# Five engines of a two-layer trunk take the words of their order tables in another order

## The chip, the cores and the metric

The program runs on all 8 cores of one Trainium2 chip at once, one launch. A time is the device time in microseconds (us) of the slowest core; lower is better. Each core has TensorE (PE, matrix products and transposes), VectorE (DVE), ScalarE (ACT), GpSimd (POOL), and SyncE (SP), which here only issues transfers from memory.

## What is computed

```python
h = rms_norm(x, norm_0) @ w_in_0              # 1024 tokens x 1024 -> q,k,v of 8 A heads, 8 B heads, forget logits, gate
A: softmax(q k^T * d**-0.5 + rel_bias[clipped distance])  over own chunk of 64 and the 8 before it
B: softmax(q k^T * d**-0.5 + cum[t] - cum[s]), s <= t,  cum = cumsum(log_sigmoid(f_logit + f_bias))
x = x + (concat(A, B) * silu(gate)) @ w_out_0
h = rms_norm(x, norm_1) @ w_in_1              # q of 16 heads, k and v of 2 heads, gate
C: rotary positions, own chunk and the one before, a sink per head
x = x + (C * silu(gate)) @ w_out_1
out = rms_norm(x, norm_f)                     # all float32
```

## The kernel before

Each core gives 128 tokens of the output. They need layer 1 for those tokens and keys of 64 tokens before them, and layer 0's keys and values for what these may see. So every core computes keys and values of layer 0 over (nearly) the whole sequence and queries only for its own.

Every float32 operand of a large product is split in two parts that TensorE can take at full rate: `hi`, a rounded copy, and `lo`, what the rounding left. Three matmuls stand for one product (hi by hi, hi by lo, lo by hi). The weights come in blocks of 1 MB, each in two halves of 512 KB. Of block n, half h: the transfers are the word `load.n` on SyncE's queue (landing in the tiles WRAW, or WRRAW for the output projections), `hi.n.h` is the rounded copy on ScalarE (`act_split`, L613), and `lo.n.h` is the subtraction on GpSimd, in a few cases of the later blocks on VectorE (`split_lo`, L618). A group of TensorE that reads the half waits for its `lo`.

Layer 0 goes in four windows w of four heads (kinds B, A, B, A). Block 4w holds values, 4w+1 queries, 4w+2 keys, 4w+3 gates; blocks 16 to 19 are the output projection, 20 to 28 layer 1's input projection (KV, then Q1 and G1 in turns), 29 to 32 its output projection. Blocks lie in few slots, so a `load` waits for the last group that reads what was there.

The words of the order tables:

- `V.w.i`, `K.w.i`, `Q.w.i`, `G.w.i` (values, keys, queries, gates of window w, part i), `O.i.j.ks`, `KV`, `Q1`, `G1`, `O1`: a group of 24 matmuls (fewer for a part of the rows) into one of three banks J, in two halves `:a` and `:b` on TensorE; the same word on ScalarE and VectorE takes the result out of the bank (for keys: ScalarE writes `hi` into KX at L761, VectorE multiplies by the norm's factor before it at L811 and writes `lo` after it at L815).
- `scores.w.s` (L1041, into banks S), `rows.w.s` on VectorE (L1117, bias and row extreme into L, it frees the bank S), `exp.w.s` on ScalarE (L1085), `probs.w.s` (TensorE transposes L into banks T at L973; ScalarE and VectorE copy them into PT as hi and lo, L978 and L982), `values.w.s` (L1065, into PV), `added` (VectorE sums PV's halves, L1136) and `fold` (two small matmuls of TensorE, L1079), `gated.w.s` (division and gate, L1159). There are six steps s a window.
- `y.i.ks`: transposes of gated results for the output projection, through the same two banks T, into yTF (i = 1) and yTP (i = 0). `scores1`, `exp1`, `probs1`, `values1`, `y1`, `rot` (rotary queries or keys) are the same in layer 1; `norm1.i` the transposes of its normed input.
- `bias`, `halo`, `gates`, `residual`, `table`, `pads`, `square`: other transfers; `cumulate`: running sums of the forget logits.

Every engine takes its words strictly in the order of its table, written out by hand as a string: TENSOR_ORDER, SCALAR_ORDER, VECTOR_ORDER, GPSIMD_ORDER, SYNC_ORDER. `stages()` turns words into items, and each item waits on counting semaphores. Two rules of the words matter below. A transpose group may write a bank T only when VectorE has emptied the use before the last. A group may write its bank J only when the third group before it is out.

Of the kernel before, what the change touches and what calls it, by code (L numbers as in the profile page):

```python
# [158 lines left out]
probs.0.4 Q.1.1:b fold.0.3 Q.1.0:a Q.1.0:b K.1.1:a K.1.1:b K.1.0:a K.1.0:b K.1.3:a probs.0.5 values.0.4 scores.1.0
K.1.3:b K.1.2:a K.1.2:b scores.1.1 G.1.0:a scores.1.2 fold.0.4 G.1.0:b values.0.5 G.1.1:a fold.0.5 probs.1.0 G.1.1:b  # L160
V.2.6:a V.2.6:b V.2.2:a V.2.2:b values.1.0 scores.1.3 V.2.3:a V.2.3:b probs.1.1 fold.1.0 V.2.7:a V.2.7:b probs.1.2
V.2.5:a V.2.5:b values.1.1 scores.1.4 V.2.1:a scores.1.5 fold.1.1 V.2.1:b V.2.0:a V.2.0:b V.2.4:a probs.1.3 values.1.2
V.2.4:b Q.2.0:a fold.1.2 Q.2.0:b Q.2.1:a values.1.3 Q.2.1:b probs.1.4 fold.1.3 K.2.1:a K.2.1:b K.2.0:a K.2.0:b K.2.3:a
K.2.3:b values.1.4 scores.2.0 probs.1.5 fold.1.4 K.2.2:a K.2.2:b G.2.1:a values.1.5 G.2.1:b scores.2.1 probs.2.0
fold.1.5 V.3.2:a V.3.2:b G.2.0:a scores.2.2 probs.2.1 values.2.0 scores.2.3 fold.2.0 G.2.0:b V.3.4:a V.3.4:b
scores.2.4 probs.2.2 values.2.1 V.3.7:a V.3.7:b probs.2.3 fold.2.1 scores.2.5 values.2.2 V.3.6:a fold.2.2 V.3.6:b
V.3.3:a V.3.3:b values.2.3 probs.2.4 V.3.5:a V.3.5:b Q.3.0:a fold.2.3 probs.2.5 Q.3.0:b K.3.0:a values.2.4 K.3.0:b
K.3.1:a fold.2.4 K.3.1:b Q.3.1:a values.2.5 Q.3.1:b scores.3.0 K.3.3:a K.3.3:b fold.2.5 scores.3.1 probs.3.0 K.3.2:a
# [5 lines left out]
rot.1 G1.0.1:a G1.0.1:b norm1.0 Q1.1.1:a Q1.1.1:b KV.0.0:a KV.0.0:b rot.2 G1.1.1:a G1.1.1:b Q1.2.1:a rot.3 Q1.2.1:b
scores1.0 scores1.1 rot.4 scores1.2 scores1.3 probs1.0 Q1.3.1:a Q1.3.1:b probs1.1 values1.0 G1.2.1:a rot.5 scores1.4
probs1.2 scores1.5 values1.1 G1.2.1:b probs1.3 probs1.4 values1.2 G1.3.1:a values1.3 scores1.6 scores1.7 y1.0123
probs1.5 values1.4 G1.3.1:b O1.0.1.0123:a O1.0.1.0123:b values1.5 probs1.6 probs1.7 O1.1.1.0123:a values1.6 y1.45
O1.1.1.0123:b values1.7 O1.0.1.45:a O1.0.1.45:b y1.67 O1.1.1.45:a O1.1.1.45:b O1.0.1.67:a O1.0.1.67:b O1.1.1.67:a
# [6 lines left out]
first.hi.4 first.hi.5 first.square.0 first.square.1 first.root.0 first.root.1 first.square.2 first.square.3 first.hi.6
first.hi.7 V.0.6 hi.1.0 first.root.2 hi.1.1 V.0.7 first.square.4 first.square.5 V.0.0 first.root.3 first.square.6
first.square.7 first.root.4 hi.2.0 V.0.1 V.0.2 V.0.3 hi.2.1 roots.0 roots.1 V.0.4 V.0.5 hi.3.0 Q.0.0 hi.3.1 Q.0.1 exps
logs roots.2 hi.4.1 K.0.0 K.0.1 hi.4.0 K.0.2 K.0.3 G.0.0 exp.0.0 G.0.1 probs.0.0 exp.0.1 exp.0.2 V.1.7 V.1.4 probs.0.1
hi.5.0 hi.6.0 probs.0.2 exp.0.3 exp.0.4 V.1.5 hi.5.1 hi.6.1 probs.0.3 V.1.2 V.1.6 V.1.3 probs.0.4 Q.1.1 Q.1.0 exp.0.5
# [1636 lines left out]
```

## Time and profile before

| | us |
|---|---|
| median of three runs | 389.69 |
| lowest run | 389.28 |
| the profiled execution, its own time | 391.21 |
| its span, slowest core (core 0) | 389.4 |
| its span, fastest core (core 6) | 382.6 |

The span reaches from a core's first to its last instruction; 1.8 us of the profiled time lie around it. Three executions are few, and the difference between the profiled one and the median is 1.5 us. Core 0 and core 7 are the two slowest, with 389.4 and 388.5 us; the next has 386.5 us. All cores run the same program on data of the same size.

### The profile page before, as it was taken

The numbers are of one execution on the slowest core, as the hardware profiler recorded it, in microseconds if no ns is written. First come the engines' busy times: TensorE is split into PE (matmuls) and PEld (weight loads), VectorE is DVE, ScalarE is ACT, GpSimd is POOL, SyncE is SP. The second block draws the span as 40 slices with busy tenths as digits, with TensorE's granted clock in tenths as the row PEclk, the third lists the DMA queues.
The fourth block names the chain that finished last, engine by engine and source line by source line (L and its number), as shares of the span: only waits on it lengthen the run. The fifth ranks groups of instructions, "written<-read, shape, count | busy, mean of one in ns | idle before, by whom it ended". The sixth has DMA issues, their size and how long they took to land.

```text
span 389.4 us, 6879 instructions; the slowest of 8 cores (382.6 to 389.4 us)
## 1 busy us (share of the span) xinstructions
PE 366.0 (94%) x2534; PEld 342.1 (88%) x2534; DVE 230.1 (59%) x615; ACT 221.3 (57%) x438; POOL 157.0 (40%) x126
## 2 busy tenths in 40 slices
...
GB/s 180 326 331 321 274 0 5 181 191 182 6 147 128 23 108 137 2 0 186 187 2 130 116 147 29 113 38 154 236 190 117 242 2 293 249 225 235 124 68 54
DMA packets 20625, 55.26 MB, mean 142 GB/s; under 512 B 5600, under 2 KB 7648, under 8 KB 20592
## 3 DMA queue, kind: packets, MB, share of 16 engines
...
HBM read 53.47 MB, written 0.56 MB: 139 GB/s over the span
## 4 chain that ended last, share of the span: by engine, by line
PE 57%; DVE 13%; DMA 11%; ACT 10%; issue 5%; SPq 3%; POOL 0%; DVEq 0%; ACTq 0%; POOLq 0%
PE J L707 38%; PE S L1041 6%; PE PV L1065 5%; PE T L973 5%; DMA WRAW<-in_w_in 5%; DMA XN<-in_x_rows 5%; DVE KX L815 2%; ACT QX L768 2%; DVE QX L828 2%; ACT KX L761 2%; DMA WRRAW<-in_w_out 2%; ACT W L613 2%; SPq L1636 1%; DVE J L811 1%; PE PV L1079 1%
## 5 line engine op out<-in xcount | busy, mean ns | idle before, releaser
L618 POOL TENSOR_TENSOR W<-WRAW,W 128x1024 fp32r<-128x1024 f32 x45 | 109.0, 2442 | 94.6 <-ACT W L613 93.9
L707 PE MATMUL J<-W,hT 128*128 128x256 f32 x912 | 120.0, 288 | 0.0
L707 PEld LDWEIGHTS J<-W,hT 128*128 128x128 f32 x912 | 114.1, 194 | 0.6 <-DVE hT L1585 0.2
L707 PE MATMUL J<-hT,W 128*128 128x512 f32 (+2 forms) x576 | 100.3, 330 | 0.4 <-DVE QX L828 0.3
L707 PEld LDWEIGHTS J<-hT,W 128*128 128x128 f32 x576 | 88.4, 189 | 8.5 <-DVE QX L828 1.3
L613 ACT ACTIVATE W<-WRAW 128x1024 fp32r<-128x1024 f32 x48 | 49.8, 1054 | 8.1 <-DMA WRAW<-in_w_in 8.0
L978 ACT ACTIVATE PT<-T 128x512 fp32r<-128x512 f32 (+2 forms) x56 | 24.6, 486 | 29.7 <-PE T L973 24.3
L982 DVE TENSOR_TENSOR PT<-T,PT 128x512 fp32r<-128x512 f32 (+2 forms) x56 | 28.6, 547 | 17.4 <-ACT PT L978 17.3
L761 ACT ACTIVATE KX<-J 64x512 fp32r<-64x512 f32 (+1 forms) x32 | 16.8, 524 | 33.7 <-DVE J L811 33.5
L1212 POOL COPY BIAS_A<-farc 128x256 f32<-128x256 f32 x8 | 3.2, 396 | 78.6 <-DVE negm L1117 78.5
L1085 ACT ACTIVATE L<-L,negm 128x640 f32<-128x640 f32 (+2 forms) x24 | 23.2, 969 | 18.1 <-DVE negm L1117 18.0
L1041 PE MATMUL S<-KX,QX 128*128 128x512 f32 (+2 forms) x128 | 28.5, 356 | 5.2 <-DVE nmpart L1117 3.0
L815 DVE TENSOR_TENSOR KX<-J,KX 64x512 fp32r<-64x512 f32 (+1 forms) x32 | 19.4, 606 | 22.9 <-ACT KX L761 22.7
L618 POOL TENSOR_TENSOR WR<-WRRAW,WR 128x1024 fp32r<-128x1024 f32 x11 | 26.1, 2398 | 15.8 <-ACT WR L613 15.7
L1041 PEld LDWEIGHTS S<-KX,QX 128*128 128x128 f32 x128 | 21.7, 193 | 7.3 <-DVE nmpart L1117 3.2
L828 DVE TENSOR_TENSOR QX<-J,QX 64x128 fp32r<-64x128 f32 (+2 forms) x48 | 13.8, 287 | 18.1 <-ACT QX L768 17.5
L768 ACT ACTIVATE QX<-J 64x128 fp32r<-64x128 f32 (+2 forms) x48 | 13.0, 271 | 15.5 <-DVE J L821 15.0
L973 PE MATMUL T<-identR,L 128*128 128x128 f32 x152 | 20.7, 273 | 0.2 <-ACT L L1085 0.2
L613 ACT ACTIVATE WR<-WRRAW 128x1024 fp32r<-128x1024 f32 x16 | 16.5, 1052 | 2.7 <-DMA WRRAW<-in_w_out 2.7
L973 PEld LDWEIGHTS T<-identR,L 128*128 128x128 f32 x152 | 17.0, 142 | 0.9 <-ACT L L1085 0.5
L1215 POOL TENSOR_TENSOR BIAS_A<-SMALL,HK 128x384 f32<-128x384 f32 x12 | 9.9, 827 | 17.2 <-DMA HK<-in_ext_bias 17.2
L1065 PE MATMUL PV<-PT,VB 128*128 128x256 f32 (+1 forms) x120 | 16.1, 281 | 0.0
...
## 6 DMA issues: line engine op xcount, KB each, us to landing
WRAW<-in_w_in SPq DMA_DIRECT2D x48, 512.0 KB, 6.5
WRRAW<-in_w_out SPq DMA_DIRECT2D x16, 512.0 KB, 6.0
xt<-in_xt SPq DMA_DIRECT2D x8, 512.0 KB, 11.7
XN<-in_x_rows SPq DMA_DIRECT2D x8, 512.0 KB, 12.0
BIAS_B<-cum_forget SPq DMA_DIRECT2D x8, 512.0 KB, 6.6
...
```

Of the source, the lines that this page charges most:

```text
L613: nc.scalar.activation(parts[HI], raw, ACT.Copy).then_inc(s_wh[h], 1)
L618: eng.tensor_tensor(parts[LO], raw, parts[HI].bitcast(F32), ALU.subtract)\
L707: mm = nc.tensor.matmul(bank_of(gr)[:, 0:width(gr)], lhsT, rhs, start=(m == 0), stop=(m == per - 1))
L761: ins = nc.scalar.activation(KX[own(h), gr.i // 2 * 2 + h, token_range(gr)], j[own(h), 0:width(gr)], ACT.Copy)
L815: ins = nc.vector.tensor_tensor(KX[other(h), head, tok], j[own(h), 0:width(gr)], KX[own(h), head, tok].bitcast(F32), ALU.subtract)
L828: ins = nc.vector.tensor_tensor(lo[rows, :], j[own(h), tokens], hi[own(h), :].bitcast(F32), ALU.subtract)
L973: mm = nc.tensor.transpose(T[use % 2][:, P * n:P * n + P], source, ident)
L978: nc.scalar.activation(out_hi, columns, ACT.Copy).then_inc(s_hi, 1)
L982: nc.vector.tensor_tensor(out_lo, columns, hi.bitcast(F32), ALU.subtract).then_inc(s_lo, 1)
L1041: mm = nc.tensor.matmul(o, queries(head, hl, i), KX[:, head, P * (k0 + j0):P * (k0 + j0 + nj)], start=((head, hl) == products[0]), stop=(( ...
L1065: mm = nc.tensor.matmul(PV[:, 2 * HD * n:2 * HD * n + 2 * rows], values, PT[c % 2][:, :, P * t + HD * n:P * t + HD * n + rows], start=(j0 ...
L1085: nc.scalar.activation(L[:, s % 2, 0:P * nk], L[:, s % 2, 0:P * nk], ACT.Exp, bias=negm[:, b, 0:1], scale=-1.0, accum_out=rs[:, b, 0:1]).t ...
```

## The change

The five tables are replaced by five others with the same words. No instruction is added or removed, and which engine takes which `lo` stays as it was. One line of `group_sources` follows from it: the group `O.i.j.014567` waited for the transposes `y.i.4567` alone, since they came last; now `y.1.01` stands behind them, so it waits for the later of the two.

```diff
 SCALAR_ORDER = """
...
-exp.3.1 hi.16.0 hi.16.1 K.3.3 hi.17.1 K.3.2 G.3.1 hi.17.0 y.1.01 y.1.4567 hi.18.0 y.0.4567 y.0.01 exp.3.2 hi.18.1
-probs.3.1 G.3.0 exp.3.3 probs.3.2 hi.19.0 hi.20.0 probs.3.3 hi.19.1 exp.3.4 exp.3.5 hi.20.1 y.1.23 hi.21.0 hi.21.1
...
+K.3.3 hi.16.0 probs.3.0 K.3.2 hi.16.1 G.3.1 exp.3.1 hi.17.1 hi.17.0 y.1.4567 y.0.4567 hi.18.0 y.1.01 y.0.01 hi.18.1
+probs.3.1 hi.19.0 exp.3.2 probs.3.2 exp.3.3 G.3.0 probs.3.3 hi.19.1 hi.20.1 y.1.23 exp.3.4 hi.20.0 probs.3.4 exp.3.5
...
-hi.25.0 G1.0.1 norm1.0 square.0 rms.0 hi.25.1 hi.26.0 KV.0.0 hi.26.1 G1.1.1 rot.2 rot.3 hi.27.0 hi.27.1 hi.28.0 exp1.0
...
+hi.24.1 G1.0.1 hi.25.0 norm1.0 hi.25.1 square.0 hi.26.0 rms.0 hi.27.0 hi.26.1 KV.0.0 G1.1.1 rot.2 rot.3 hi.27.1
...
 TENSOR_ORDER = """
...
-K.3.2:b G.3.1:a G.3.1:b G.3.0:a G.3.0:b scores.3.2 y.1.01 y.1.4567 values.3.0 scores.3.3 y.0.4567 y.0.01
...
+G.3.1:a G.3.1:b scores.3.1 G.3.0:a scores.3.2 G.3.0:b y.1.4567 values.3.0 y.0.4567 scores.3.3 fold.3.0 y.1.01 y.0.01
...
 SYNC_ORDER = """
-x.0 pads square first.0 first.1 first.2 first.3 x.1 x.2 x.3 x.4 x.5 x.6 rows.0 rows.1 rows.2 rows.3 x.7 load.1 rows.4
...
+first.0 first.1 x.0 x.1 first.2 x.2 first.3 x.3 rows.0 x.4 x.5 x.6 rows.1 x.7 rows.2 rows.3 rows.4 rows.5 load.1
...
             elif gr.what == "O":
                 if gr.i == 0:
                     pe.wait_ge(s_blank, 1)
-                ks = LATE_K["O"] if gr.ks == LATE_K["O"] else (4, 5, 6, 7)
-                pe.wait_ge(s_lo, TUSE["y", gr.i, ks] + 1)
+                parts = [LATE_K["O"]] if gr.ks == LATE_K["O"] else [(0, 1), (4, 5, 6, 7)]
+                pe.wait_ge(s_lo, max(TUSE["y", gr.i, ks] for ks in parts) + 1)
```

On ScalarE at the end of layer 0's last window, before the change (KX are keys, WR_89, WR_83 and WR_84 are blocks 16, 17 and 18, SGF the gates `G.3.1`):

```order
L613 ACTIVATE WR_89<-WRRAW_97 128x1024 x2
L761 ACTIVATE KX<-J 64x352 x2
L613 ACTIVATE WR_83<-WRRAW_91 128x1024
L761 ACTIVATE KX<-J 64x352 x2
L777 ACTIVATE SGF<-J,rsh 128x256
L779 ACTIVATE SGF<-SGF,rsh 128x256
L613 ACTIVATE WR_83<-WRRAW_91 128x1024
L978 ACTIVATE yTF<-T 128x256
```

And after it, where every line of the kernel's body is numbered one lower:

```order
L760 ACTIVATE KX<-J 64x352 x2
L612 ACTIVATE WR_89<-WRRAW_97 128x1024
L977 ACTIVATE PT_131<-T 128x384
L977 ACTIVATE PT_132<-T 128x256
L760 ACTIVATE KX<-J 64x352 x2
L612 ACTIVATE WR_89<-WRRAW_97 128x1024
L776 ACTIVATE SGF<-J,rsh 128x256
L778 ACTIVATE SGF<-SGF,rsh 128x256
L1084 ACTIVATE L,rs<-L,negm 128x640
L612 ACTIVATE WR_83<-WRRAW_91 128x1024 x2
L977 ACTIVATE yTF<-T 128x512
```

The copy `hi.17.1`, which stood between the keys `K.3.3` and `K.3.2`, now stands behind `K.3.2`, the gates and an exponential.

On VectorE at the same place, before (BIAS_A2 is the bias of `rows.3.2`):

```order
L815 TENSOR_TENSOR KX_98<-J0,KX_98 64x352 x2
L618 TENSOR_TENSOR WR7_89<-WRRAW7_97,WR7_89 128x1024
L618 TENSOR_TENSOR WR1_83<-WRRAW1_91,WR1_83 128x1024
L1117 ISA L_127,nmpart_163<-S0,BIAS_A2_142 128x384
L1117 ISA nmpart_163 128x1
L1117 ISA L_127,negm_160<-S1,BIAS_A2_142,nmpart_163 128x256
L1117 ISA negm_160 128x1
L982 TENSOR_TENSOR yTF_52<-T0,yTF_52 128x256
```

And after:

```order
L617 TENSOR_TENSOR WR7_89<-WRRAW7_97,WR7_89 128x1024
L1116 ISA L_127,nmpart_163<-S0,BIAS_A2_142 128x384
L1116 ISA nmpart_163 128x1
L1116 ISA L_127,negm_160<-S1,BIAS_A2_142,nmpart_163 128x256
L1116 ISA negm_160 128x1
L617 TENSOR_TENSOR WR1_83<-WRRAW1_91,WR1_83 128x1024
L1135 TENSOR_REDUCE ysum_159<-PV 128x128
L981 TENSOR_TENSOR yTF_52<-T0,yTF_52 128x512
L981 TENSOR_TENSOR yTP_51<-T1,yTP_51 128x256
```

`rows.3.2` has moved ahead of the subtraction `lo.17.1`, and `y.1.4567` ahead of `y.1.01`.

On TensorE in window 1, before; `K.1.x` are the products of 352 columns, and the first row of 384 and 256 columns is `scores.1.0`:

```order
L707 MATMUL J<-hT_49,W_64 128x352 x60
L973 MATMUL T<-identR,L 128x128 x7
L1065 MATMUL PV<-PT_131,VB 128x256 x4
L1065 MATMUL PV<-PT_132,VB 128x256 x4
L1041 MATMUL S<-KX,QX 128x384 x2
L1041 MATMUL S<-KX,QX 128x256 x2
L707 MATMUL J<-hT_49,W_64 128x352 x36
```

And after:

```order
L706 MATMUL J<-hT_49,W_64 128x352 x48
L1064 MATMUL PV<-PT_131,VB 128x256 x4
L1064 MATMUL PV<-PT_132,VB 128x256 x4
L706 MATMUL J<-hT_49,W_64 128x352 x48
L1078 MATMUL PV<-foldI,ysum 128x64
L1040 MATMUL S<-KX,QX 128x384 x2
L1040 MATMUL S<-KX,QX 128x256 x2
```

All four key groups (96 matmuls) now come ahead of `scores.1.0`, where before 60 did.

## Rows read from the trace of the kernel before

**Rows 1.** Page, head and parts 1 and 4: span, busy shares, chain of waits.

```profile
span 389.4 us, 6879 instructions; the slowest of 8 cores (382.6 to 389.4 us)
...
PE 366.0 (94%) x2534; PEld 342.1 (88%) x2534; DVE 230.1 (59%) x615; ACT 221.3 (57%) x438; POOL 157.0 (40%) x126
...
PE 57%; DVE 13%; DMA 11%; ACT 10%; issue 5%; SPq 3%; POOL 0%; DVEq 0%; ACTq 0%; POOLq 0%
```

**Rows 2.** Spans and granted clock of two of the cores.

```profile
core 0: 389.4 us, clock 0.975
...
core 7: 388.5 us, clock 0.979
```

**Rows 3.** Timeline of core 0 around 280 us (start, length, engine, line, operation).

```profile
276.26 3.04 PE L707 MATMUL J<-W,hT 128*128 128x256 f32 x24
...
277.28 1.06 ACT L613 ACTIVATE WR<-WRRAW 128x1024 fp32r<-128x1024 f32 x1 [2.68 <-DMA WRRAW<-in_w_out]
278.36 0.93 ACT L761 ACTIVATE KX<-J 64x352 fp32r<-64x352 f32 x2
...
280.41 4.54 DVE L618 TENSOR_TENSOR WR<-WRRAW,WR 128x1024 fp32r<-128x1024 f32 x2
...
281.45 2.42 POOL L618 TENSOR_TENSOR WR<-WRRAW,WR 128x1024 fp32r<-128x1024 f32 x1 [5.19 <-ACT WR L613]
...
284.98 0.56 DVE L1117 CUSTOM_DVE_ANT_0 L<-S,BIAS_A 128x384 f32<-128x384 f32 x1
...
285.60 1.44 PE L1041 MATMUL S<-KX,QX 128*128 128x384 f32 x4 [3.05 <-DVE nmpart L1117]
```

**Rows 4.** Stretches of core 0: busy PE, PEld, DVE, ACT, POOL, granted clock, DMA.

```profile
284.00:288.00 4.00, 2.40 (x9) 2.00 (x10) 3.62 (x10) 0.43 (x2) 0.41 (x2) 0.59 0.97 173
288.00:292.00 4.00, 4.00 (x15) 3.23 (x14) 3.46 (x5) 1.87 (x4) 1.12 (x3) 0.56 0.46 166
...
sum 28.70, PE 24.32 PEld 21.31 DVE 20.45 ACT 17.08 POOL 9.10; mean PE 3.47 PEld 3.04 DVE 2.92 ACT 2.44 POOL 1.30
```

**Rows 5.** The same stretches on core 7.

```profile
284.00:288.00 4.00, 2.67 (x10) 1.84 (x11) 3.82 (x12) 1.05 (x3) 0.40 (x1) 0.82 1.02 267
288.00:292.00 4.00, 4.00 (x19) 3.32 (x18) 2.60 (x4) 2.12 (x5) 1.50 (x3) 0.75 0.64 216
...
sum 28.70, PE 25.56 PEld 22.42 DVE 21.49 ACT 18.15 POOL 11.00; mean PE 3.65 PEld 3.20 DVE 3.07 ACT 2.59 POOL 1.57
```

**Rows 6.** A whole subtraction on VectorE elsewhere, grouped by line and form.

```profile
L618 DVE TENSOR_TENSOR W<-WRAW,W 128x1024 fp32r<-128x1024 f32 x3 | 3.7, 1221 | 0.0
```

**Rows 7.** Who TensorE waited for, core 0, the `cumulate` word.

```profile
PE S L1441 <- DVE fe L1593: 0.6, 1, 0.6
```

**Rows 8.** TensorE of core 0 around 128 us.

```profile
128.09 0.83 PE L1041 MATMUL S<-KX,QX 128*128 128x384 f32 x4 [1.00 <-DVE KX L815]
```

**Rows 9.** TensorE of core 0 around 199 us.

```profile
199.05 0.86 PE L1065 MATMUL PV<-PT,VA 128*128 128x256 f32 x5 [0.80 <-DVE YTF L1159]
```

**Rows 10.** TensorE of core 0 around 347 us.

```profile
347.71 1.08 PE L1327 MATMUL S<-KX,QZ 128*128 128x128 f32 x8 [1.24 <-DVE KX L1315]
349.17 0.44 PE L973 MATMUL T<-identR,QR 128*128 128x128 f32 x2 [0.38 <-DVE QR L1265]
```

**Rows 11.** Stretches of core 0 at the start of layer 1's attention, columns as above.

```profile
348.00:352.00 4.00, 3.43 (x21) 3.09 (x20) 3.34 (x14) 3.18 (x9) 3.61 (x2) 0.70 1.07 331
352.00:356.00 4.00, 4.00 (x20) 4.00 (x20) 2.47 (x12) 3.92 (x11) 2.43 (x4) 0.50 0.95 367
```

**Rows 12.** ScalarE of core 0, copies of transposed exponentials in layer 1.

```profile
367.84 0.37 ACT L978 ACTIVATE PT<-T 128x256 fp32r<-128x256 f32 x1
```

**Rows 13.** VectorE of core 0, the same words.

```profile
369.32 0.40 DVE L982 TENSOR_TENSOR PT<-T,PT 128x256 fp32r<-128x256 f32 x1
```

**Rows 14.** Transfers issued at 279.33 us: name, count, size, us to landing.

```profile
WRRAW<-in_w_out SPq DMA_DIRECT2D x1, 512.0 KB, 4.6
```

**Rows 15.** Transfers issued around 348 us, same columns.

```profile
WRRAW<-in_w_out SPq DMA_DIRECT2D x3, 512.0 KB, 9.4
```

More of the change, by code:

```diff
@@ L159 @@
[L159 to L168, printed above, removed]
@@ L174 @@
[L174 to L178, printed above, removed]
```

126 lines of the change are left out of this document (70 added, 56 removed).

## The prediction, made before the changed kernel was run

> **What bounds the kernel now.** The page comes first: TensorE is busy in 94% of the slowest core's span and carries 57% of the chain that ended last, so the other engines cost time only where TensorE waits for them [rows 1]. The sum of those waits is what a new order can win. The spans come second: core 0 is the slowest with 389.4 us and core 7 next with 388.5, so a gain on core 0 alone is worth 0.9 us and then core 7 sets the time [rows 2]. Third come the waits of TensorE, longest first, and the timeline around the longest. That one is 3.05 us at 285.60, where `scores.3.3` waits for `rows.3.2` [rows 3]. The same rows tell how it comes about. ScalarE stood idle for 2.68 us at the copy `hi.17.1`, whose transfer landed at 277.28, with the keys `K.3.2` queued behind it (278.36). VectorE then ran the subtractions `lo.16.1` and `lo.17.1` from 280.41 for 4.54 us, with `rows.3.2` queued behind them (284.98). Fourth, the stretches: from 276 to 304.7 core 0 has TensorE busy for 24.32 of 28.70 us, so 4.38 idle, and the granted clock is 0.59 and 0.56 of full in two slices of 4 us, which loses (0.41 + 0.44) x 4 = 3.4 us more: 7.8 us in all [rows 4]. On core 7 it is 3.14 us idle and (0.18 + 0.25) x 4 = 1.7 of clock: 4.9 us [rows 5]. Full clock is 2.4 GHz, and such slices are part 1.2 GHz. The clock fell after a wait of 3 us. These 30 us are the one large loss that the change touches.
>
> **The parts of the change.** I go through the places in order of time. The sum is made on the profiled execution and on core 7, since that core will be the last if core 0 gains as much as I think; core 0 stands beside it.
>
> *Start.* The transfers of `pads` and `square` leave the head of SyncE's queue, and `roots.0` and `roots.1` move ahead. The first key group still needs block 2, whose transfer is queued behind the same megabytes as before, so I count nothing for all that. `cumulate` waits 0.6 us for VectorE's forget gates [rows 7]; VectorE now has those one group earlier. Gain 0.6, at worst 0.
>
> *Window 1.* `scores.1.0` waits 1.0 us for the low half of a key group that ended just before it [rows 8]. With all 96 key matmuls ahead, the group it waits for is one group older: 24 matmuls of 352 columns cover 1.0 us several times. The same move makes the last key group leave its bank late for `G.1.0`, which I bound at the wait removed. I take a gain of 0.6, between 0 and 1.0.
>
> *Window 2.* `values.1.4` waits 0.8 us for `gated.1.3` on VectorE [rows 9], which stood behind two evacuations and now stands ahead of `Q.2.0`. Gain 0.8, at worst 0.3, since the queries are then 0.4 us later and `K.2.0` asks for them.
>
> *Window 3 to output projection.* `hi.17.1` no longer stands ahead of `K.3.2`. ScalarE reaches it after `exp.3.1`, when its data has long landed, so the 2.68 us of idling goes, and `rows.3.2` is ahead of `lo.17.1`, so the wait of 3.05 us goes too. What is late next is `y.1.01` and the group behind it, `O.1.1.014567:a`, which now need `y.1.4567` and then `y.1.01` out of VectorE. From the end of `scores.3.1` the chain is: rows about 1.1 us, `exp.3.1` about 1.0, `hi.17.1` 1.06 [rows 3], `lo.17.1` 1.22 if nothing disturbs it [rows 6], then six short operations of VectorE (`added.3.0`, `y.1.4567`, `y.0.4567`, the gate, `gated.3.0`, `y.1.01`) of 0.4 to 0.6 us, with two queues to cross: 3.3. Together 7.7 us. TensorE has work for 6.1 meanwhile: one gate group of 24 matmuls (24 x 0.12 = 2.9, from 3.04 for 24 with the last one's tail [rows 3]), two score words of about 0.7, and 1.8 of transposes, values and fold. So 1.6 us of new waiting, in two pieces; bounds 1.0 and 2.5. Then the clock. If two short waits leave it alone, it is at full rate; if not, 1.7 us are lost again, the slices of core 7. I take half of that, 0.8. Core 7: 4.9 - 1.6 - 0.8 = 2.5 gained, between 0.7 and 3.9. Core 0: 7.8 - 1.6 - 0.8 - 0.9 = 4.5, the last 0.9 because its slices were worse, between 2.0 and 6.8.
>
> *Copies ahead in layer 1.* `hi.25.0` now stands ahead of `norm1.0` and `hi.27.0` ahead of `KV.0.0`: two copies of 1.06 us on ScalarE [rows 3] in the chain from `norm1.0` to the rotated keys, for which `scores1.0` waited 1.24 us already [rows 10]. It waits up to 1.9 more. Back comes the wait of 0.38 at `rot.4` [rows 10], since `Q1.3.1:a` now lies ahead of it. The granted clock was 0.70 and 0.50 there, a loss of (0.30 + 0.50) x 4 = 3.2 us [rows 11], and with a longer wait it should fall again. If ScalarE's spare time takes the copies up, and the clock holds, the place gains 1.9. Bounds: a gain of 1.9 and a loss of 1.5. I take a loss of 0.5.
>
> *Tail.* `values1.4` now follows `probs1.4` with only `y1.0123` and `probs1.5` between, some 0.65 us of transposes, where a whole gate group lay too. The copies that it waits for take 0.37 on ScalarE [rows 12] and 0.40 on VectorE [rows 13], with a crossing each: loss 0.4, between 0.1 and 1.0.
>
> *New ties.* `values.0.3`, `G.1.0`, `scores.2.0`, `probs.2.4` (behind `hi.14.0`) and `probs.3.2` (behind `hi.19.0`) stand with about a microsecond of slack or less by my count. I put 0.5 us on all of them, between 0 and 2.
>
> *Sum.* Core 7: -0.6 - 0.6 - 0.8 - 2.5 + 0.5 + 0.4 + 0.5 = -3.1, so 388.5 becomes 385.4. Core 0: -0.6 - 0.6 - 0.8 - 4.5 + 0.5 + 0.4 + 0.5 = -5.1, so 384.3. The slowest span goes from 389.4 to 385.4, by 4.0. The profiled execution had 391.21 in all, 1.5 above the median of 389.69; the median goes to 389.69 - 4.0 = **385.7 us**.
>
> **A rule to weigh.** On core 0 two subtractions of VectorE took 4.54 us, where one alone takes 1.22, and GpSimd's `lo.17.0` ran from 281.45 for 2.42 us beside the second [rows 3, 6]: that one took about 3.3, so 2.1 too much. The Trainium skill, page "SBUF — State Buffer", section "Who interferes with whom", says that a VectorE instruction with two inputs in SBUF contends with a GpSimd instruction that reads SBUF, and that the one that issues first holds the shared ports until it is done. The trace agrees with it; the sum above goes by 1.22, and by the rule it would be 2.1 us more if GpSimd is first (rival 2).
>
> **The rivals.**
>
> 1. *Every wait falls short and the clock holds.* Core 7 gains 0.6 + 1.0 + 0.8 + 3.3 + 1.9 and loses 0.3: 7.3, so the median is about 382.4, and with core 0's bound as low as 380. For it: the waits at 128 and 199 us did not cost the clock. Against it: `scores1.0` lost it after 1.24 us [rows 10, 11].
>
> 2. *The collision stays.* In the new order `hi.17.0` follows `hi.17.1` on ScalarE at once, and the subtraction of the first on GpSimd may begin before VectorE comes to `lo.17.1`, which now has `rows.3.2` ahead of it. Then `lo.17.1` takes 2.1 us longer, and all of it lies on the chain of 7.7 us: 385.7 + 2.1 = 387.8. By my count VectorE is first by 0.9 us, so this is less likely than not. It is this result that the rule of the Trainium skill's page named above would give.
>
> 3. *The gain is spent at the ties.* New waits of 1.0 us, the size of the one at 128 us [rows 8], at three or four of the tied places, or a clock that falls where it had not: 387.5 to 390, no change.
>
> 4. *Slower: a late transfer of block 19.* `hi.19.0` now stands ahead of `exp.3.2` on ScalarE, and `probs.3.2` on TensorE waits for that. Its transfer starts only when the last gate group has left the slot and took 4.6 us [rows 14]. With 4.6 it lands about when ScalarE gets to the copy. Others of this size, issued when the queue was full, took 9.4 [rows 15]. From about 5.5 us on, each microsecond more goes onto TensorE: at 9.4 it is 4.8 us more, and a wait that long costs 1.7 to 3.4 of clock on top. 385.7 + 6.5 to 8.2 = 392 to 394. Against it: fewer transfers are queued at that moment than in the long case.
>
> **How the numbers follow.** My forecast, 383.4 to 387.6 by its own bounds, has 0.43; the first rival (380 to 383.4) 0.25; the second 0.09 and the third 0.16 (387.6 to 390.5 together); the fourth 0.07. To leave out no more than 2 in 10 the range takes 380.8 to 391.0. Two per cent, which is about what a measurement of this kernel can tell from no change, is 7.8 us: faster than 381.9 has 0.2, from the lower half of the first rival and gains on core 7 that I have not seen; slower than 397.5 needs the fourth rival and a lost clock elsewhere, 0.05; the rest 0.75.
>
> **What would show it.** In the profile of the changed kernel: no idle time of ScalarE at `hi.17.1`; `lo.17.1` at about 1.2 us (3.3 under the second rival); a wait of 1 to 2.5 us at `y.1.01` and `O.1.1.014567:a` and none of 3 us at `scores.3.3`; the clock in the slices that follow; `scores1.0` waiting about 3 us; `scores.1.0` and `values.1.4` without a wait; `probs.3.2` with little. I am wrong if core 7 keeps its loss around 285 us, if the wait at `scores1.0` does not grow, or if the start moves by more than a microsecond, since the order of the first transfers is the part I have priced at nothing.

## The result: 378.2 us, 3% faster

The changed kernel takes 378.2 us (median of four runs, 377.52 to 378.4). Its ratio to the kernel before, measured beside it, is 0.9702 with a 95% interval of 0.9683 to 0.9722. I had forecast 385.7 with a range down to 380.8, so the direction was right and the size was not: the gain is 11.5 us between the medians and I had 4.0. Some executions of every kernel here ran slower with the cores of one die or both at a lower clock, and all ratios leave those out, so that s1_first below rests on two executions and the others on three or more.

The page of the kernel after; in the third line each digit is the granted clock of TensorE in one of 40 slices, in tenths:

```profile
span 376.6 us, 6879 instructions; the slowest of 8 cores (374.8 to 376.6 us)
...
PE 358.8 (95%) x2534; PEld 337.7 (90%) x2534; DVE 226.0 (60%) x615; ACT 220.8 (59%) x438; POOL 157.8 (42%) x126
...
PEclk9899999999999999999999999999999999999998
...
PE 77%; DVE 7%; DMA 6%; ACT 5%; issue 3%; SPq 1%; DVEq 0%; ACTq 0%
```

TensorE is busy for 7 us less than before on the page's core [rows 1], and for 6.8 less on core 7 (365.6 before), though it does the same work: its matmuls take longer in stretches at half clock. It carries 77% of the chain now, where it carried 57%. Between the second slice and the last none shows a lower clock. The spans:

```profile
core 0: 374.9 us, clock 0.988
...
core 7: 376.6 us, clock 0.992
```

Core 7 is 11.9 us faster and core 0 14.5 [rows 2]. The cores lie within 1.8 us of each other now, where they lay within 6.8.

Where the time went is read best between words that both orders have in common, with the same work between them. In us, from TensorE's timelines (core 0, then core 7; "first" is a core's first instruction):

| stretch | before | after | gain on core 7 | I had |
|---|---|---|---|---|
| first to `K.0.0:a` | 45.8, 46.1 | 45.6, 45.3 | 0.8 | 0 |
| to `G.0.0:a` | 24.0, 24.0 | 22.8, 22.8 | 1.2 | 0.6 |
| to `K.2.1:a` | 111.2, 112.1 | 109.7, 109.7 | 2.4 | 0.6 |
| to `O.0.0.014567:a` | 123.7, 121.5 | 116.0, 116.7 | 4.8 | 3.3 |
| to `norm1.0` | 28.6, 28.7 | 27.7, 27.7 | 1.0 | 0 |
| to `values1.7` | 42.7, 43.0 | 39.7, 40.9 | 2.1 | a loss of 0.9 |
| to the end | 13.3, 13.1 | 13.3, 13.5 | -0.4 | 0 |

The last column leaves out the 0.5 us that I put on new ties. Two long stretches of core 7 show how much of it is clock. The kernel before (columns as in rows 4):

```profile
276.00:305.00 29.00, 25.86 (x156) 22.64 (x155) 21.49 (x49) 18.15 (x32) 11.28 (x10) 0.94 0.62 176
...
346.00:360.00 14.00, 12.04 (x79) 11.54 (x80) 9.73 (x40) 10.99 (x30) 9.57 (x6) 0.76 0.65 221
```

and the kernel after:

```profile
276.00:305.00 29.00, 27.98 (x165) 24.28 (x164) 20.03 (x49) 18.16 (x37) 13.75 (x14) 1.00 0.66 200
...
346.00:360.00 14.00, 13.29 (x101) 12.22 (x101) 11.16 (x50) 13.07 (x37) 13.57 (x11) 1.00 0.50 142
```

A clock of 0.94 over 29 us is 1.7 us lost, and 0.76 over 14 us is 3.4. Both are 1.00 after. So up to 5.1 of the 11.9 us of core 7 are the clock, and I had counted on 0.9 of them (1.7 less the 0.8 I took as lost again). It is a bound: where TensorE would have waited anyway, a low clock costs nothing.

The last stretch but one has to be taken apart at `scores1.0`, since two things of opposite sign lie in it. From `norm1.0` to `scores1.0` core 7 takes 13.9 us before and 16.1 after, 2.2 more. From `scores1.0` to `values1.7` it takes 29.1 before and 24.9 after, 4.2 less. In the kernel before, the clock held there on cores 4 and 6 all the same, and they take 26.8 and 27.0 us; the other six take 27.0 to 29.1. Every core of the changed kernel takes 24.8 to 24.9. So some 2 us of that gain are waits of the old order, and the clock is worth up to 2.3 there, not 3.4.

The place at 277 us answers to rows 3. Core 7 of the kernel after, all engines:

```profile
274.40 1.99 ACT L612 ACTIVATE WR<-WRRAW 128x1024 fp32r<-128x1024 f32 x2
...
275.70 1.22 DVE L617 TENSOR_TENSOR WR<-WRRAW,WR 128x1024 fp32r<-128x1024 f32 x1
...
276.47 2.69 POOL L617 TENSOR_TENSOR WR<-WRRAW,WR 128x1024 fp32r<-128x1024 f32 x1 [5.97 <-ACT WR L612]
...
278.00 0.41 PE L972 MATMUL T<-identR,YTF 128*128 128x128 f32 x2 [0.25 <-DVE yTF L981]
...
279.40 1.42 PE L706 MATMUL J<-WR,yTF 128*128 128x512 f32 x5 [0.77 <-DVE yTF L981]
```

ScalarE takes `hi.17.1` and `hi.17.0` in a row (274.40), VectorE begins `lo.17.1` at 275.70 and GpSimd `lo.17.0` at 276.47, and `lo.17.1` takes 1.22 us. TensorE waits 0.25 us at `y.1.01` and 0.77 at `O.1.1.014567:a`; with the pauses between their matmuls that is 1.5 us more than the same words take without a wait. I had 1.6, so near that luck had a part: it is the difference of two sums of rounded durations. What was wrong at this place is the clock, which did not fall. The waits of TensorE that are left on core 7, leaving out the start:

```profile
PE T L972 <- DVE V L855: 1.6, 1, 1.6
...
PE S L1326 <- DVE KX L1314: 1.1, 1, 1.1
PE J L706 <- DVE yTF L981: 0.8, 1, 0.8
PE T L972 <- DVE PT L981: 0.7, 1, 0.7
```

The first two stand ahead of layer 1's attention: 1.6 us at `rot.3` and 1.1 at `scores1.0`, 2.7 in all, where my sum had 3.1. The wait at `scores1.0` itself did not grow; what came was put on `rot.3`, which had not waited before. On core 6 it is 3.0 in all, and on the other six 1.6 to 1.9. Cores 6 and 7 have more because ScalarE waited there for a transfer. On core 7 it was that of `hi.26.0`:

```profile
328.93 1.06 ACT L612 ACTIVATE W<-WRAW 128x1024 fp32r<-128x1024 f32 x1 [1.05 <-DMA WRAW<-in_w_in]
```

and on core 6 that of `hi.27.0`, for 1.32 us. The clock fell on no core.

### The profile page after: what moved, and what is told of

Same layout as the page of the kernel before. It is cut to its first block, busy times and chain, and to the rows that moved or that the text cites. A ratio compares the mean times of both kernels' runs of the same rounds, so it can differ in the third digit from the quotient of the medians.

```text
span 376.6 us, 6879 instructions; the slowest of 8 cores (374.8 to 376.6 us)
## 1 busy us (share of the span) xinstructions
PE 358.8 (95%) x2534; PEld 337.7 (90%) x2534; DVE 226.0 (60%) x615; ACT 220.8 (59%) x438; POOL 157.8 (42%) x126
## 4 chain that ended last, share of the span: by engine, by line
PE 77%; DVE 7%; DMA 6%; ACT 5%; issue 3%; SPq 1%; DVEq 0%; ACTq 0%
PE J L706 55%; PE PV L1064 5%; PE T L972 5%; DMA WRAW<-in_w_in 5%; PE S L1040 4%; DMA xt<-in_xt 2%; PE S L706 2%; PE T L706 2%; PE PV L1341 1%; PE PV L1078 1%; DVE PT L981 1%; DVE L L1116 1%; PE PV L706 1%; PE S L1326 1%; ACT PT L977 1%
## 5 line engine op out<-in xcount | busy, mean ns | idle before, releaser
L706 PE MATMUL J<-W,hT 128*128 128x256 f32 x912 | 118.0, 285 | 0.0
L706 PEld LDWEIGHTS J<-W,hT 128*128 128x128 f32 x912 | 112.2, 191 | 0.5 <-DVE hT L1584 0.2
L981 DVE TENSOR_TENSOR PT<-T,PT 128x512 fp32r<-128x512 f32 (+2 forms) x56 | 28.7, 548 | 15.5 <-ACT PT L977 15.5
L814 DVE TENSOR_TENSOR KX<-J,KX 64x512 fp32r<-64x512 f32 (+1 forms) x32 | 19.4, 606 | 21.2 <-ACT KX L760 21.0
L1040 PE MATMUL S<-KX,QX 128*128 128x512 f32 (+2 forms) x128 | 27.9, 350 | 0.0
L706 PE MATMUL J<-WVF,hT 128*128 128x264 f32 x72 | 11.0, 318 | 4.7 <-DVE hT L914 2.5
```

The source lines that it names most:

```text
L706: mm = nc.tensor.matmul(bank_of(gr)[:, 0:width(gr)], lhsT, rhs, start=(m == 0), stop=(m == per - 1))
L814: ins = nc.vector.tensor_tensor(KX[other(h), head, tok], j[own(h), 0:width(gr)], KX[own(h), head, tok].bitcast(F32), ALU.subtract)
L981: nc.vector.tensor_tensor(out_lo, columns, hi.bitcast(F32), ALU.subtract).then_inc(s_lo, 1)
L1040: mm = nc.tensor.matmul(o, queries(head, hl, i), KX[:, head, P * (k0 + j0):P * (k0 + j0 + nj)], start=((head, hl) == products[0]), stop=(( ...
```

## Experiments

The question is why the clock held, and what the parts of the new order are worth. Ratios are to the kernel before, measured beside it on the same chip, with 95% intervals. A difference between two variants is the difference of their ratios.

### Thirds of the change

Both orders share places at which every engine has done the same words. Cut there, the new order can stand in one part alone: up to `K.2.1` (s1_first), from there to `norm1.0` (s2_middle), and behind it (s3_layer1). In each, all five tables are old but for that part; of s3_layer1, for instance:

```diff
 TENSOR_ORDER
...
-scores1.0 scores1.1 rot.4 scores1.2 scores1.3 probs1.0 Q1.3.1:a Q1.3.1:b probs1.1 values1.0 G1.2.1:a rot.5 scores1.4
+scores1.0 scores1.1 Q1.3.1:a rot.4 scores1.2 probs1.0 Q1.3.1:b G1.2.1:a values1.0 scores1.3 probs1.1 rot.5 G1.2.1:b
...
```

> The kernel before with the new tables only up to the first key group of window 2 (all five engines cut at words where both orders have done the same work). Theory 1, the gain is the sum of local waits: TensorE's words reached this place 2.9 us (core 0) to 4.4 us (core 7) earlier in the new kernel, and the rest keeps its old waits, so 389.7 becomes 385.5 to 386.5. Theory 2, the stretches are coupled (transfers and the clock later depend on what comes before): the end moves by less than 1.5 us or more than 6.

Measured: 0.9908 (0.9886 to 0.9929), 3.6 us less, as theory 1 had it.

> The kernel before with the new tables only from window 2's second key group to the end of layer 0 (up to norm1.0). Theory 1: 5.8 us (core 7) to 8.7 us (core 0) less in this stretch, so 382 to 384. Theory 2: the wait around 285 us goes but the clock falls later instead, 385 or more.

Measured: 0.9906 (0.9872 to 0.9940), 3.7 us less, where theory 1 had 5.8 or more: a miss. From `G.3.1:a` to `O.0.0.014567:a` every core takes 25.9 us, as in the changed kernel, where the kernel before takes 27.9 to 31.3 (and has 0.6 us less work there, since `scores.3.1` comes earlier). In the end less came out than this says. Layer 1 kept its old order, and the clock fell there on six cores: from `scores1.0` to `values1.0` the cores take 6.8 to 12.2 us here, where those of the kernel before take 6.6 to 10.0, and the core with 12.2 sets the time. So the low clock of layer 1 cost the slowest core more here than before, in part as theory 2 had it.

> The kernel before with the new tables only from norm1.0 on (layer 1). Theory 1: 1.7 us (core 7) to 2.9 us (core 0) less, 387 to 388, with the clock held at 346 to 360 us although scores1.0 and rot.3 together wait about 3 us. Theory 2, the clock there held only since the stretch came earlier or after a cleaner layer 0: the longer wait costs about 2 us and the clock falls as before, 389.5 to 391.

Measured: 0.9919 (0.9897 to 0.9941), 3.2 us less, a little more than theory 1 had. The clock held in layer 1 on all eight cores, behind an old layer 0 in which it fell on all eight. From `scores1.0` to `values1.0` seven cores take 6.1 us, as in the changed kernel, and core 0 takes 7.1, with a wait of 0.76 for ScalarE. So the full clock of layer 1 does not need a clean layer 0; theory 2 falls.

The three ratios multiply to 0.9735, and the change has 0.9702. The thirds add up within their intervals, and each is worth about 1%.

### The old order in layer 1, and the copies

l1_old is the changed kernel with the old order of TensorE, ScalarE and VectorE between `scores1.0` and `probs1.1`; the copies ahead of `rot.3` stay new. The diff of TensorE is the one above, turned round.

> The changed kernel with the old order of TensorE, ScalarE and VectorE from scores1.0 to probs1.1 only (Q1.3.1 behind all four score words again). Theory A, the clock held because TensorE has gate and query groups between the score words: the old order brings back the low clock (0.5 to 0.8 in the two slices behind scores1.0) and 1.5 to 3 us, 380 to 381.5 where the changed kernel has 378.2. Theory B, the clock held because everything before was cleaner: it holds here too, and the time is 378 to 379.

Measured: 0.9799 (0.9727 to 0.9871), 3.8 us slower than the changed kernel's 0.9702; the two intervals just don't meet. TensorE of core 3:

```profile
339.37 1.08 PE L1326 MATMUL S<-KX,QZ 128*128 128x128 f32 x8 [1.11 <-DVE KX L1314]
340.83 0.44 PE L972 MATMUL T<-identR,QR 128*128 128x128 f32 x2 [0.38 <-DVE QR L1264]
341.46 1.94 PE L1326 MATMUL S<-KX,QZ 128*128 128x128 f32 x8 [0.19 <-DVE negm L1364]
```

After the wait of 1.11 us come 8 short matmuls, a wait, two transposes, a wait. The stretches of the same core (columns as in rows 4):

```profile
340.00:344.00 4.00, 3.43 (x19) 3.08 (x18) 3.93 (x13) 2.77 (x12) 3.48 (x2) 0.66 1.01 270
344.00:348.00 4.00, 4.00 (x21) 4.00 (x20) 2.26 (x12) 2.99 (x7) 1.70 (x1) 0.50 0.99 306
348.00:352.00 4.00, 4.00 (x36) 4.00 (x36) 2.54 (x9) 2.31 (x5) 4.00 (x5) 0.99 0.40 161
```

The clock is 0.66 and then 0.50, which is 1.2 GHz throughout, and 0.99 in the third. On core 6, with the same order and waits:

```profile
340.00:344.00 4.00, 4.00 (x36) 4.00 (x36) 3.89 (x14) 3.94 (x10) 1.47 (x3) 1.00 1.03 354
344.00:348.00 4.00, 4.00 (x36) 3.87 (x34) 2.60 (x10) 3.49 (x12) 4.00 (x2) 1.00 0.43 117
```

it held. It fell on six cores of eight and held on two. In the changed kernel, where `Q1.3.1:a` lies behind `scores1.1`, it held on all eight, with a wait of 0.5 to 1.8 us at `rot.3`, twelve projection matmuls and a wait of 1.1 or 1.2 us ahead of it. So the order behind `scores1.0` matters, as theory A has it. The other profiles bear this out, but not as a rule without exception. With the new order there the clock held on 24 cores of 24 in the changed kernel, s3_layer1 and hi14_only, and on 12 of 40 in the five variants of this text that brought a new wait close to it. With the old order it held on 17 of 64 in eight kernels, and 7 of those 17 are in one of them, sync_rest, with the same waits. That it is the projection matmuls between the waits which keep the clock is my reading; no run moved them alone.

The loss of l1_old is also not clock alone. From `scores1.0` to `values1.7` cores 5 and 6, whose clock held, take 27.0 us, the other six 28.3 to 29.7, and the changed kernel 24.9. So the old order costs 2.1 us in waits (0.38 and 0.19 of them in the rows above, 0.7 later on), and the low clock 1.3 to 2.7 on top.

The Trainium skill, page "TensorE: Matmul & The Clock Gate", section "What's actually happening", says that the lower clock is the default and that activity releases it. The rows agree with the second half: on core 3 TensorE is busy for all of 344 to 348 at 1.2 GHz, and the slice behind has a clock of 0.99. They do not tell core 3 from core 6.

copies_late is the changed kernel with ScalarE's old order from `hi.25.0` to `rot.3`:

```diff
-hi.24.1 G1.0.1 hi.25.0 norm1.0 hi.25.1 square.0 hi.26.0 rms.0 hi.27.0 hi.26.1 KV.0.0 G1.1.1 rot.2 rot.3 hi.27.1
+hi.24.1 hi.25.0 G1.0.1 norm1.0 square.0 rms.0 hi.25.1 hi.26.0 KV.0.0 hi.26.1 G1.1.1 rot.2 rot.3 hi.27.0 hi.27.1
```

> The changed kernel with ScalarE's old order from hi.25.0 to rot.3, so that hi.25.0 and hi.27.0 no longer stand ahead of norm1.0 and KV.0.0. If those two copies cost the 1.9 us of my prediction, norm1.0 to scores1.0 goes from 14.9 to 16.3 us back to 13.9, and the time to 376.3 to 377.2. If ScalarE's spare time had taken them up, or block 27 comes late instead, it stays at 378.

Measured: 0.9782 (0.9742 to 0.9823), 3.1 us slower than the change. One part of its premise was a misreading, in the prediction too: `hi.25.0` stood ahead of `norm1.0` before the change, and stands there in every variant. What the change put ahead of `KV.0.0` is `hi.27.0` and `hi.26.1`, still two copies. From `norm1.0` to `scores1.0` only core 6 came back to 13.9 us; the others take 14.2 to 17.8. TensorE of core 0:

```profile
337.58 1.08 PE L1326 MATMUL S<-KX,QZ 128*128 128x128 f32 x8 [1.25 <-DVE KX L1314]
340.06 2.90 PE L706 MATMUL J<-W,hT 128*128 128x256 f32 x12 [1.40 <-POOL W L617]
```

and GpSimd:

```profile
337.54 2.37 POOL L617 TENSOR_TENSOR W<-WRAW,W 128x1024 fp32r<-128x1024 f32 x1 [0.68 <-ACT W L612]
```

`scores1.0` waits 1.25 us, as before, but `Q1.3.1:a` behind it waits another 1.40 for GpSimd's `lo.27.0`, which began at 337.54 as `hi.27.0` came late. On this core and five others the clock fell behind these two waits: 12 matmuls took 2.90 us, where they take 1.6. It did not on cores 3 and 6. So the early copy is what lets `Q1.3.1:a` stand in its new place without a wait. Either half of this change, the copies or the place of `Q1.3.1`, loses 3 to 4 us without the other.

### Two words at 277 us

m17_both is the kernel before with the two moves that I had made the core of my sum; m17_act has the first line's move alone and m17_dve the second's.

```diff
 SCALAR_ORDER
-K.3.3 hi.17.1 K.3.2 G.3.1 hi.17.0
+K.3.3 K.3.2 G.3.1 hi.17.1 hi.17.0
 VECTOR_ORDER
-lo.16.1 lo.17.1 rows.3.2
+lo.16.1 rows.3.2 lo.17.1
```

> The kernel before with two words moved: the copy hi.17.1 on ScalarE behind K.3.2 and G.3.1, and rows.3.2 on VectorE ahead of lo.17.1. If these two carry the gain of window 3, the wait of 3 us at scores.3.3 goes and with it the low clock behind it: core 0 gains 5 to 6 us up to O.0.0.014567:a, core 7 about 3, and the time is 385.5 to 387. If the clock falls all the same, or lo.17.1 collides with lo.17.0 of GpSimd, the gain is 1 to 2 us and the time 388 to 389.

> The kernel before with one word moved: hi.17.1 on ScalarE behind K.3.2 and G.3.1. Theory ScalarE: its idle wait for the transfer was the cause, and this alone gives the 2 us of the two moves together (0.995 of before). Theory VectorE: rows.3.2 still stands behind lo.16.1 and lo.17.1, and lo.17.1 now begins later, so scores.3.3 waits as long or longer: 389.5 to 392, no gain or a loss.

> The kernel before with one word moved: rows.3.2 on VectorE ahead of lo.17.1. hi.17.1 still waits for its transfer ahead of K.3.2. scores.3.3 no longer waits 3 us, but lo.17.1 runs after rows.3.2 and so beside lo.17.0 of GpSimd, at 2.8 to 3.4 us, and y.0.4567 and O.0.1.014567 wait for what is behind it: 388.5 to 390, within 1 us of before. If VectorE's order had been the cause, 386.

Measured: both 0.9948 (0.9932 to 0.9964), ScalarE's alone 0.9889 (0.9843 to 0.9934), VectorE's alone 0.9969 (0.9941 to 0.9997). By the ratios one move gives more than the two, though their intervals just meet. I had expected nothing of it. From `G.3.1:a` to `O.0.0.014567:a` the cores take 25.1 to 25.7 us with ScalarE's move alone, 27.0 to 28.7 with both and 26.1 to 29.6 with VectorE's alone. VectorE in m17_act, core 3:

```profile
279.37 2.36 DVE L618 TENSOR_TENSOR WR<-WRRAW,WR 128x1024 fp32r<-128x1024 f32 x2
281.76 0.56 DVE L1117 CUSTOM_DVE_ANT_0 L<-S,BIAS_A 128x384 f32<-128x384 f32 x1
```

and its GpSimd:

```profile
281.36 2.61 POOL L618 TENSOR_TENSOR WR<-WRRAW,WR 128x1024 fp32r<-128x1024 f32 x1 [3.89 <-ACT WR L613]
```

The two subtractions take 2.36 us together. The second, `lo.17.1`, had begun at 280.51, 0.85 us ahead of GpSimd's, and is not slowed. `rows.3.2` is at 281.76, and TensorE waits 0.23 us for it. It is so on all eight cores, and the clock fell on none of them at this place. In m17_both VectorE does `rows.3.2` in between:

```profile
278.57 1.23 DVE L618 TENSOR_TENSOR WR<-WRRAW,WR 128x1024 fp32r<-128x1024 f32 x1
280.06 0.56 DVE L1117 CUSTOM_DVE_ANT_0 L<-S,BIAS_A 128x384 f32<-128x384 f32 x1 [0.26 <-PE S L1041]
...
281.18 2.85 DVE L618 TENSOR_TENSOR WR<-WRRAW,WR 128x1024 fp32r<-128x1024 f32 x1
```

GpSimd is first with its own:

```profile
280.57 2.38 POOL L618 TENSOR_TENSOR WR<-WRRAW,WR 128x1024 fp32r<-128x1024 f32 x1 [4.08 <-ACT WR L613]
```

and `lo.17.1` takes 2.85 us, with `y.0.4567` of TensorE behind it:

```profile
284.51 0.41 PE L973 MATMUL T<-identR,YTP 128*128 128x128 f32 x2 [2.55 <-DVE yTF L982]
```

The wait has only moved, from `scores.3.3` to `y.0.4567`. That is my second rival, in another kernel than the one I made it for. On all eight cores GpSimd is first by 0.6 us here and `lo.17.1` takes 2.8 to 2.9. In m17_dve GpSimd is first too, by 1.3 to 1.6 us, and `lo.17.1` takes 2.0 to 2.2. In the kernel before GpSimd was first by only 0.1 us, on all eight cores, and `lo.17.1` took 3.4. That ScalarE no longer stands idle ahead of `K.3.2` is common to m17_act and m17_both; what ScalarE's move alone has beyond it is that VectorE goes first.

### Which subtraction comes first

swap_only is the changed kernel with one pair of ScalarE's copies in the other order.

```diff
-rms.0 hi.27.0 hi.26.1 KV.0.0
+rms.0 hi.26.1 hi.27.0 KV.0.0
```

> The changed kernel with hi.26.1 ahead of hi.27.0 on ScalarE, one pair of words. Theory port: the order of these two copies decides which engine issues its subtraction first; lo.26.1 on GpSimd then begins 1.0 us earlier, just ahead of lo.25.1 on VectorE, which takes 3.3 us instead of 1.2, and KV.0.0 and rot.3 wait behind it: 2.5 us in one piece at rot.3, the clock falls on about half of the cores, 381 to 383. Theory copies, the loss in two_copies came from KV.0.0 and hi.27.0 changing places: lo.25.1 stays at 1.2 us and the time at 377.5 to 378.5.

Measured: 0.9798 (0.9780 to 0.9817), 3.7 us slower than the change, as the theory of the port had it; the clock fell on four cores of eight. First the changed kernel, core 0: VectorE's `lo.25.1`,

```profile
331.21 1.23 DVE L617 TENSOR_TENSOR W<-WRAW,W 128x1024 fp32r<-128x1024 f32 x1
```

GpSimd's `lo.26.1` and `lo.27.0`,

```profile
331.95 5.06 POOL L617 TENSOR_TENSOR W<-WRAW,W 128x1024 fp32r<-128x1024 f32 x2 [1.00 <-ACT W L612]
```

and TensorE at `rot.3` and `scores1.0`:

```profile
333.85 0.33 PE L972 MATMUL T<-identR,QR 128*128 128x128 f32 x1 [0.47 <-DVE V L855]
...
336.70 1.08 PE L1326 MATMUL S<-KX,QZ 128*128 128x128 f32 x8 [1.10 <-DVE KX L1314]
```

Then swap_only, core 0, VectorE:

```profile
330.76 3.27 DVE L617 TENSOR_TENSOR W<-WRAW,W 128x1024 fp32r<-128x1024 f32 x1
```

GpSimd, `lo.26.0`, `lo.26.1` and `lo.27.0` in one row:

```profile
328.09 8.16 POOL L617 TENSOR_TENSOR W<-WRAW,W 128x1024 fp32r<-128x1024 f32 x3 [0.62 <-ACT W L612]
```

and TensorE at `rot.3`:

```profile
335.44 0.33 PE L972 MATMUL T<-identR,QR 128*128 128x128 f32 x1 [2.50 <-DVE V L855]
```

`lo.26.1` is the second of the three and began at 330.55 here, 0.21 us ahead of `lo.25.1`, and `lo.25.1` took 3.27 us in place of 1.23. In the changed kernel `hi.27.0` held `lo.26.1` back to 331.95, and VectorE was 0.74 us ahead; GpSimd lost 0.3 us. All eight cores of each kernel show the same, 1.22 or 1.23 us against 3.27 to 3.29. The Trainium skill, page "SBUF — State Buffer", section "Who interferes with whom", has the rule: the one that issues first keeps the shared ports to its end. The rows agree: 1.2 us when VectorE was first (`lo.17.1` and `lo.25.1` in the changed kernel, `lo.17.1` in m17_act) and 2.0 to 3.4 when GpSimd was, the longer the less it was ahead (m17_dve, m17_both, swap_only, and the kernel before [rows 3]).

### Attempts at a faster order

The new order leaves waits that looked easy. best1 is copies_late with `lo.17.1` behind `y.1.01` on VectorE and `hi.31.0` behind `y1.0123` on ScalarE. two_copies is the changed kernel with `hi.14.0` behind `exp.2.4` and `hi.27.0` behind `KV.0.0`; best2 is two_copies with `y.1.01` and `y.1.4567` ahead of the halves of `G.3.0`; hi14_only has `hi.14.0` moved and nothing else.

```diff
 SCALAR_ORDER
-hi.14.0 probs.2.3 exp.2.4 V.3.2
+probs.2.3 exp.2.4 hi.14.0 V.3.2
-rms.0 hi.27.0 hi.26.1 KV.0.0
+rms.0 hi.26.1 KV.0.0 hi.27.0
 TENSOR_ORDER
-scores.3.1 G.3.0:a scores.3.2 G.3.0:b y.1.4567
+scores.3.1 y.1.01 G.3.0:a scores.3.2 y.1.4567 G.3.0:b
```

> copies_late with two more moves: lo.17.1 on VectorE behind y.1.01, ahead of which O.1.1.014567:a waited 0.8 us in the new order, and hi.31.0 on ScalarE behind y1.0123, where probs1.5 waited 0.7 us. Sum of local waits: another 1.3 to 1.7 us, 375 to 376. If lo.17.1 now collides with GpSimd's lo.17.0, it takes 2 us longer and the gain of that move is gone: 376 to 377.

> The changed kernel with two copies of ScalarE moved: hi.14.0 behind exp.2.4 (it held ScalarE for 9.5 us until its transfer landed, with probs.2.3 behind it, and TensorE waited 0.3 to 1.1 us), and hi.27.0 behind hi.26.1 and KV.0.0 (on cores 6 and 7, the slowest two, it waited 1.3 us for its transfer, and rot.3 on TensorE with it). Local waits: 0.8 to 1.5 us less on the slowest core, 376.7 to 377.4 beside 378.2. If the copies only push lo.27.0 on GpSimd so late that Q1.3.1:a waits, as in copies_late, the clock falls again there: 379 to 382.

> two_copies with the transposes y.1.01 and y.1.4567 ahead of the two halves of G.3.0 on TensorE (and their words on ScalarE and VectorE likewise), so that the wait of 1.5 us in two pieces ahead of O.1.1.014567:a goes: 1.0 to 1.5 us less than two_copies, 375.3 to 376.4. If lo.17.1 on VectorE, now one transpose group later, falls behind lo.17.0 of GpSimd, it takes 2 us more and the move gives nothing.

> The changed kernel with the copy hi.14.0 on ScalarE behind probs.2.3 and exp.2.4 instead of ahead of them. In two_copies that took TensorE's stretch from K.2.1 to G.3.1 to 90.2 us on every core, where the changed kernel has 90.1 to 91.6 (91.6 and 91.2 on cores 3 and 4, 90.8 and 90.5 on cores 7 and 6, which are the slowest two). If nothing behind it answers, the slowest core gains 0.3 to 0.6 us: 377.6 to 377.9. If the later stretches answer again, as in three of my four other variants, 379 or more.

Measured: best1 0.9813 (0.9758 to 0.9867), two_copies 0.9797 (0.9769 to 0.9825), best2 0.9924 (0.9891 to 0.9958), hi14_only 0.9698 (0.9681 to 0.9714). Three of the four gave back 1.0 to 2.2 of the 3.0 per cent that the change had won, and the fourth is level with it.

best1 kept the wait that it was made against; TensorE of core 3 at `probs1.5`:

```profile
356.13 0.41 PE L972 MATMUL T<-identR,LP 128*128 128x128 f32 x2 [0.70 <-DVE PT L981]
```

and the stretch of 25.9 us at 277 stayed as it was too: `O.1.1.014567:a` waited for the chain of transposes itself, not for `lo.17.1` on VectorE. From `values1.0` to `values1.7` it takes 19.4 us, where the changed kernel and copies_late take 18.7. The rest of its loss is that of copies_late. two_copies brought the collision of swap_only: `lo.25.1` takes 3.3 us on all eight cores. In best2, ScalarE of core 3 shows what `y.1.01` waited for when it was taken early:

```profile
278.13 0.38 ACT L977 ACTIVATE yTF<-T 128x256 fp32r<-128x256 f32 x1 [3.20 <-PE J L706]
```

Its target yTF takes the place of operands that the last gate group still reads, so the copy stood 3.20 us, with the words behind it, and the wait came out at `fold.3.0`:

```profile
283.00 0.69 PE L1078 MATMUL PV<-foldI,ysum 128*128 128x64 f32 x2 [2.35 <-DVE ysum L1135]
```

The clock then fell on all eight cores. hi14_only did what it should: from `K.2.1:a` to `G.3.1:a` every core takes 90.2 us, where the changed kernel has 90.1 to 91.6. Its ratio of 0.9698 beside 0.9702 cannot be told from the change: the cores that it helps most, 3 and 4, were not the slowest.

### The transfers alone

sync_rest is the kernel before with SyncE's new order behind the first 25 words. The lines that turned out to matter:

```diff
 SYNC_ORDER
...
-bias.2.3 bias.2.4 bias.2.5 bias.3.0 load.14 halo.2
+bias.2.3 bias.2.4 halo.2 bias.2.5 bias.3.0 load.14
...
```

> The kernel before with only SyncE's new order from load.4 on. No word of a computing engine moves. If transfers matter by themselves (block 28 ahead of block 30, block 19 ahead of bias.3.5), 0.5 to 1.5 us either way; if only the order of the computing engines matters, 389.3 to 390.3, as before.

Measured: 1.0236 (1.0217 to 1.0256), 9.2 us slower, worse than any of my numbers. VectorE of core 5:

```profile
244.41 0.69 DVE L1117 CUSTOM_DVE_ANT_0 L<-S,BIAS_P 128x512 f32<-128x512 f32 x1 [7.26 <-DMA BIAS_P<-cum_forget]
```

TensorE:

```profile
246.28 0.69 PE L1079 MATMUL PV<-foldI,ysum 128*128 128x64 f32 x2 [5.71 <-DVE ysum L1139]
```

`halo.2` waits for gates that the old order delivers late; `bias.2.5` is now queued behind it on SyncE, and `rows.2.5` stood 7.26 us for that transfer. SyncE of this core issued `halo.2` at 236.67 and `bias.2.5` at 238.02; in the kernel before it had issued `bias.2.5` at 219.46, ahead of `halo.2` at 233.46. Behind the wait the clock fell on all eight cores. The new order of SyncE is only good with the new order of the others.

## Why the prediction was wrong

The step that failed is the clock, and with it what I took each place to be worth. For layer 1 I forecast a loss of 0.5 us, since the wait would grow and "with a longer wait it should fall again"; core 7 waited longer, the clock held, and the place gained 2.1. In window 3 I had half of the old low clock lost again, and none was. The 8.8 us that core 7 gained beyond my 3.1 are, by the table: 0.8 at the first transfers, 0.6 up to `G.0.0`, 1.8 up to `K.2.1`, 1.5 up to the output projection, 1.0 in it, 3.0 in layer 1 with its tail, 0.4 lost at the end, and 0.5 that I had put on ties. At most 4.2 of them are clock. The rest is waits that I had shaded, left out, or replaced by ties.

- **Start, windows 1 and 2.** The waits that I named went, and no tie took their place. I had taken less than the rows said at one (0.6 of 1.0 at `scores.1.0`), and added only the waits that the view of waits names. On core 7 the words from `K.0.0` to `cumulate` took 1.2 us more before than after, `values.0.4` with `scores.1.0` 1.2, and `K.2.1` to `values.1.4` 1.7: 4.1, where I had 2.0. The first transfers, which I had priced at nothing, gave 0.8; no run took them alone.
- **Window 3 to output projection.** The chain of 7.7 us against 6.1 of work was right, 1.5 us of waiting measured for 1.6. Half a stretch of low clock, 0.8 us, was not there. `lo.17.1` at 1.22 us held, since VectorE was first by 0.8 us (I had 0.9).
- **The output projection** was not in my sum at all; `y.0.23` and `rot.0` had waited 1.0 us on core 7 and do not now.
- **Copies ahead in layer 1.** This is the place that I had most wrong. I named the wrong copy (`hi.25.0` had stood ahead of `norm1.0` before; `hi.26.1` is the second of the two), but the length came near on cores 6 and 7: 2.2 us more up to `scores1.0` on core 7, for 1.9, and in part because of a late transfer. On the other six it is 0.5 to 1.3. I had the clock fall again behind it, and it held on every core. I judged the clock by the sum of the waiting (l1_old, copies_late). And behind `scores1.0` I counted 0.38 us of old waiting that comes back, at `rot.4`, where it is some 2 (l1_old, cores 5 and 6). I had even called window 3 the one large loss that the change touches, with the 3.2 us of low clock in layer 1 in my own rows. I also saw in the copies only their 1.06 us on ScalarE. That `hi.27.0` feeds `Q1.3.1:a` in its new place, and that it holds `lo.26.1` back behind `lo.25.1`, I had not looked for (copies_late, swap_only).
- **Tail.** `probs1.5` waits 0.7 us for its bank; I had 0.4, at `values1.4`.
- **New ties**, 0.5 us for all: `probs.2.4` behind `hi.14.0` is the one that came true, with 1.0 and 0.8 us on cores 3 and 4, 0.3 or less on 6 and 7 and nothing on the rest. It cannot be seen in the time (hi14_only).
- **The rivals.** The first, every wait short and the clock at full rate, was the one that came, and went further than its 382.4 and its floor of 380. The second did not happen in the changed kernel. Of the third only the tie above is left. The fourth didn't come either: block 19's copy found its data.

What stays open: which property of the new order keeps the clock, and why it fell on some cores and not on others with the same words and nearly the same waits (six of eight in l1_old, one of eight in sync_rest, four of eight in two_copies); what the new order of the first transfers is worth by itself; and the 0.3% between the product of the thirds and the whole, which the intervals cover. How much of s1_first is due to which of its moves wasn't tried. The waits and clocks of single cores are those of one profiled execution of each kernel.
